# Moving the filler matmuls of a hybrid decoder layer: other fill counts, other eviction points, a later weight load

## The chip, the cores and the metric

The kernel runs on one core of a Trainium2 chip. A core has a matrix engine, TensorE (PE in the rows), and the engines VectorE (DVE), ScalarE (ACT) and GpSimd (POOL); SyncE (SP) issues most of the transfers. Each engine works through its own list of instructions in order, and they meet only at semaphores: an instruction waits until a counter has reached a value. Matmuls write to PSUM, which has eight banks, and another engine has to evict the result before the bank can be used again. The metric is the device time of one execution in microseconds (us); lower is better.

## The reference

Two layers are applied to 512 prompt positions and to 8 samples of 8 positions each, 576 rows of 1024 numbers, all in float32. In each layer:

```
h = rmsnorm(x, norm_g)
proj = h @ w_in          # split into lru_x, lru_z, nsa_q, nsa_kv, nsa_z, nsa_g, dn_qkv, dn_z, dn_a, dn_b, merge_g
out_lru = (rg_lru(causal_conv(lru_x))      * silu(lru_z)) @ w_lru_out
q, k = rope(rmsnorm(nsa_q)), rope(rmsnorm(k of nsa_kv))
out_nsa = ((compressed + selected + window attention)(q, k, v) * silu(nsa_z)) @ w_nsa_out
out_dn  = (rmsnorm(gated_delta(conv(dn_qkv)))             * silu(dn_z)) @ w_dn_out
merged = mg[0] * out_lru + mg[1] * out_nsa + mg[2] * out_dn      # mg = sigmoid(merge_g)
x = x + merged @ w_out
```

For the samples the attention also reads 1024 cached positions from pages that a page table names, and 512 window rows; recurrent states go in and come out.

## The kernel before

**Two kinds of PE work.** The dense work is the projection `h @ w_in`, the three output projections and the last one. It is written as a generator, `dense()` (L785), which yields one matmul at a time. It runs over UNITS (L195), in a fixed order; a unit is 128 columns by one half (288) of the rows. A unit of a `w_in` column block is eight steps (contraction over 1024), a unit "ow" of an output projection four. One step is one matmul of 128x288 and two records in the trace. The other kind is the dependent work: norms, the gated delta rule, transposes, attention. Each piece of it waits for another engine.

**How they are mixed.** The program order of PE is written by hand. `fill(n, end)` (L845) takes n steps of the dense stream, unless the stream has already reached `end`, and `dense_to(end)` (L851) takes all up to `end`. Units alternate between PSUM banks 0 and 1, so a unit may begin only when the unit two before it has been evicted (L792). Who evicts is part of the unit: ACT ("A") or DVE ("V"). The kinds in order are sm, lx, lz, dc, q, kv, nz, dz; then, from U_MG0, pairs of mg (a merge gate, eight steps, evicted by ACT with a Tanh) and ow (four steps, evicted by DVE). Columns U_MG0 to U_MG2 are the pairs of the first branch: 16 pairs, 192 steps. From q to U_MG0 there are 36 units, 288 steps.

**How the evictions are placed.** DVE and ACT run ahead of nothing: their lists hold evictions where `take_to(end)` or `take_before(name, count)` is called. The latter evicts all units that PE has completely issued before its count-th step of that name (`began`, L1821 for DVE, L1470 for ACT). Where such a call is missing, the units wait until the next one.

**Order of the stage in question.** Per layer: convolutions and the turned tails (lo_t); the norms "dn" and "dn_k" (squares on ACT, sums on PE at L862, logarithm and exponential on ACT, `broadcast` L875 on PE, product on DVE at L1836, bm_ok); the gated delta rule (L977 to L1154), which ends with the states of the samples: four heads, each two matmuls on PE (L1150), an addition and a masked copy on DVE; then the norms "o", "k" and "q" (L1156 to L1167), the rotation of keys and queries on DVE (L2051 to L2062), whose swapped rows GpSimd fetches, the transposes of keys and values to token order (kt_t, L1173), the block means, and the attention units of the prompt (L1198): 71 slots, in pairs. A pair issues two score matmuls (L1208); DVE takes the maximum (L2118), ACT the exponential (L1628) and the division (L1619); probabilities are turned on PE (L1234), copied by DVE or ACT, and multiplied with the values (L1221). 120 dense steps are spread over the slots. Behind that comes the attention of the samples (from L1266), with the second branch as its filler.

**Weights.** `w_in` is read into a ring of two slots (`ring`, semaphores w_in0 and w_in1), each of 256 columns; `owr` is such a ring for the output projections. `weights(n)` (L535) waits on SP until the slot's former content has been used up (pj), and issues the transfer. From U_MG0 a slot of the ring lasts for two mg and their ow: 48 steps. Slots 19 to 22 belong to the first branch; odd ones are on w_in1. SP's list is one queue: what waits there holds back all that is behind it. Before the page loads of the first two samples, SP waits for st_ok and dn_ok (L620, L621); dn_ok is given by DVE when the gated-delta output is complete, just before the rotations. A page load needs its number read from memory first.

**Start.** The rows x are loaded as four prompt tiles and two halves of the sample rows, and each has a semaphore but the sample rows share theirs with tile 3. ACT squares a tile (L1407), takes the root, DVE inverts it (L1720), ACT scales (L1418), PE turns, DVE multiplies with the gain (L1695).

## Time and profile before

| what | value |
|---|---|
| three runs, median | 1944.25 us (1944.09, 1944.25, 1951.2) |
| the profiled execution | 1951.2 us, span 1949.4 us |
| PE, matmul | 1905.1 us busy, 98% of the span |
| PE, weight loads | 1373.2 us, 70% |
| DVE / ACT / GpSimd | 750.3 / 510.1 / 88.4 us |
| DMA | 167.75 MB, 86 GB/s on average |
| granted clock of PE | 0.990 of full speed, mean |

The span runs from the first to the last instruction; the time of an execution holds a little more. Busy time of PE is summed over pipelined matmuls. The trace gives for each instruction its start, its duration, its line and, in square brackets, how long the engine had been idle before it and what released it. A row may stand for several instructions in a run (x8). Rows of a queue (SPq) tell when a transfer was issued and how long the issue took, not how long the transfer was; the time to landing is told apart.

### The profile page before, as it was taken

What the parts mean: (1) busy time and instruction counts of PE and PEld (TensorE: products, weight loads), DVE (VectorE), ACT (ScalarE), POOL (GpSimd) and SP (SyncE); (2) the same over time, 40 slices, a digit from 0 to 9 for tenths busy, and PEclk for the clock granted to TensorE, in tenths of its full rate; (3) what the DMA queues carried; (4) which work ended last, traced back from release to release, by engine and by line L of the source; (5) the groups of instructions that cost most, each with busy time, mean ns of one, the idle gap of its engine ahead of it and who ended that gap; (6) DMA issues with size and microseconds to landing.
All of it is one profiled execution on the core that took longest, in us unless ns stands there. A gap on an engine that the chain in (4) does not pass through costs nothing.

```text
span 1949.4 us, 29504 instructions
## 1 busy us (share of the span) xinstructions
PE 1905.1 (98%) x11822; PEld 1373.2 (70%) x11822; DVE 750.3 (38%) x1838; ACT 510.1 (26%) x1153; POOL 88.4 (5%) x132
## 2 busy tenths in 40 slices
PE   7999999999899999999999999999999999999999
PEld 5777788885655677777467777888756556777763
DVE  2549333313555343311125574342244544333110
ACT  3142302014366321100112332121134662111000
POOL 0000201011200000000000011010111000000000
PEclk9999999989999999999999999999899999999999
DMA  7222301112411155344042141020224112553501
GB/s 251 79 65 67 90 24 28 40 49 91 150 56 33 53 161 175 112 133 124 1 160 82 44 113 44 23 45 28 64 77 156 44 33 84 163 163 90 199 12 38
DMA packets 183007, 167.75 MB, mean 86 GB/s; under 512 B 48656, under 2 KB 174018, under 8 KB 182294
## 3 DMA queue, kind: packets, MB, share of 16 engines
q1 hardware_dynamic: 178644, 147.79, 25.1%
q0 software_dynamic: 4064, 18.03, 2.5%
q8 instruction: 93, 1.52, 0.3%
q14 instruction: 44, 0.36, 0.1%
q10 hardware_dynamic: 162, 0.05, 0.0%
HBM read 151.34 MB, written 21.71 MB: 89 GB/s over the span
## 4 chain that ended last, share of the span: by engine, by line
PE 93%; DVE 3%; ACT 2%; issue 1%; DMA 0%; ACTq 0%; DVEq 0%
PE PS L837 64%; PE PS L777 6%; PE PS L1208 2%; PE PS L1221 2%; PE PS L1039 2%; PE PS L1057 1%; PE PS L1059 1%; PE PS L1277 1%; PE PS L1128 1%; PE PS L943 1%; PE PS L1150 1%; PE PS L1362 1%; PE PS L1287 1%; PE PS L1071 1%; PE PS L883 1%
## 5 line engine op out<-in xcount | busy, mean ns | idle before, releaser
L837 PE MATMUL PS<-hT,ring 128*128 128x288 f32 x3968 | 1057.9, 412 | 8.2 <-DVE arena L1925 3.7
L837 PEld LDWEIGHTS PS<-hT,ring 128*128 128x128 f32 x3968 | 730.1, 191 | 223.4 <-issue 28.6
L837 PE MATMUL PS<-zs,owr 128*128 128x288 f32 x768 | 212.4, 415 | 10.4 <-DVE arena L1805 7.4
L837 PEld LDWEIGHTS PS<-zs,owr 128*128 128x128 f32 x768 | 144.7, 193 | 53.6 <-DVE arena L1805 8.3
L777 PEld LDWEIGHTS PS<-con,arena 128*128 128x128 f32 (+5 forms) x934 | 107.2, 139 | 70.6 <-issue 44.4
L777 PE MATMUL PS<-con,arena 128*128 128x128 f32 (+5 forms) x934 | 143.6, 279 | 13.0 <-DMA arena<-in_nsa_k_norm 11.3
L837 PE MATMUL PS<-arena 128*128 128x512 f32 (+1 forms) x320 | 124.8, 593 | 2.1 <-issue 2.1
L1466 ACT ACTIVATE sg<-PS 128x288 f32<-128x288 f32 x96 | 38.7, 403 | 301.3 <-PE PS L837 301.3
L1809 DVE SCALAR_TENSOR_TENSOR mpr<-sg,PS 128x288 f32<-128x288 f32 x64 | 29.1, 454 | 208.7 <-PE PS L837 206.1
L837 PEld LDWEIGHTS PS<-arena 128*128 128x128 f32 (+1 forms) x320 | 52.7, 179 | 71.1 <-issue 70.9
L1769 DVE SCALAR_TENSOR_TENSOR arena<-arena,par 128x512 f32<-128x512 f32 x192 | 99.5, 518 | 6.8
L2118 DVE CUSTOM_DVE_ANT_0 PS<-PS,con 128x128 f32<-128x128 f32 (+3 forms) x128 | 61.9, 506 | 67.9 <-PE PS L1208 67.8
L1628 ACT ACTIVATE arena<-PS,sm 128x128 f32<-128x128 f32 (+3 forms) x128 | 66.9, 525 | 75.6 <-DVE sm L2118 70.0
L1701 DVE TENSOR_TENSOR arena<-arena,PS 128x512 f32<-128x512 f32 (+3 forms) x70 | 43.5, 622 | 79.9 <-PE PS L1059 49.6
L1619 ACT ACTIVATE arena<-arena,sm 128x128 f32<-128x128 f32 (+3 forms) x128 | 64.7, 552 | 24.4 <-DVE sm L1695 24.4
L1695 DVE TENSOR_TENSOR arena<-PS,con 128x512 f32<-128x512 f32 (+3 forms) x66 | 39.8, 636 | 67.0 <-PE PS L1039 48.6
L1221 PE MATMUL PS<-arena 128*64 128x256 f32 x320 | 51.8, 404 | 3.0 <-DVE zs L1695 3.0
L1208 PE MATMUL PS<-arena 64*128 64x128 f32 (+3 forms) x256 | 51.8, 482 | 1.8 <-ACT arena L1628 1.8
L1817 DVE SCALAR_TENSOR_TENSOR arena<-PS,arena 128x512 f32<-128x512 f32 x18 | 12.5, 692 | 103.9 <-PE PS L837 97.2
L1059 PE MATMUL PS<-arena 64*64 64x64 f32 (+1 forms) x816 | 51.2, 218 | 0.0
L1057 PE MATMUL PS<-arena 64*64 64x64 f32 (+1 forms) x800 | 51.2, 221 | 0.0
L1057 PEld LDWEIGHTS PS<-arena 64*64 64x64 f32 x800 | 41.2, 134 | 10.8 <-DVE arena L1695 9.2
(283 smaller groups left out, 1693.3 us busy)
## 6 DMA issues: line engine op xcount, KB each, us to landing
ring<-in_w_in SPq DMA_DIRECT2D x54, 1024.0 KB, 5.3
arena<-in_cache_nsa_kv SPq DMA_DIRECT2D x128, 192.0 KB, 2.7
ring<-in_w_in SPq DMA_DIRECT2D x32, 256.0 KB, 3.8
arena<-in_state_nsa_win SPq DMA_DIRECT2D x32, 256.0 KB, 3.4
arena<-in_cache_nsa_kv SPq DMA_DIRECT2D x128, 64.0 KB, 1.8
arena<-in_w_out SPq DMA_DIRECT2D x4, 2048.0 KB, 9.8
out_win_sample<-in_state_nsa_win POOLq DMA_DIRECT2D x2, 4032.0 KB, 22.6
arena<-in_x_prompt SPq DMA_DIRECT2D x8, 512.0 KB, 8.6
```

The lines of the kernel that those rows point to most:

```text
L777: return nc.tensor.transpose(dst, src, ident[0:src.shape[0], 0:src.shape[0]])
L837: ins = mm(to, w, x, start=start, stop=stop, skip_group_check=True)
L1057: mm(new[0][m], Y[m, h, m], blocks(w[m], sz, 0), start=True, stop=True)
L1059: ins = mm(new[1][m], w[m, m], blocks(Y[m, h], sz, 1), start=True, stop=True)
L1208: mm(PS[:, 4 + g, 0:q0 + P], qk7[m, r, q0:q0 + P], qk7[m, 5 + br, 0:q0 + P], start=True, stop=True).then_inc(s["a_s"], 1)
L1221: ins = mm(PS[g * HD:(g + 1) * HD, 7, rp * 2 * P:(rp + 1) * 2 * P], ktok[:, kb, col:col + HD], pTring[j % 2][:, g * 2 * P:(g + 1) * 2 * P] ...
L1619: A(p, p, ACT.Copy, scale=sm8[:, 7, u % 8:u % 8 + 1]).then_inc(s["a_n"], 1)
L1628: A(pring[slot % PRING][:, 0:width], PS[:, 4 + slot % 2, 0:width], ACT.Exp, scale=-1.0, bias=sm8[:, 0, k:k + 1], accum_out=sm8[:, 1, k:k + ...
L1695: return V.tensor_tensor(dst, a, b, ALU.mult)
L1701: return V.tensor_tensor(dst, a, b, ALU.subtract)
L1769: ins = stt(out=d, in0=e, scalar=w(j), in1=d, op0=ALU.mult, op1=ALU.add)
L2118: V.tensor_tensor_reduce(out=raw, in0=raw, in1=C("causal")[:, 3 * P - q0:4 * P], scale=-1.0, scalar=-NEG, op0=ALU.add, op1=ALU.min, accum_ ...
```

## The change

Six edits, in both layers where they stand in the layer loop:

1. Prompt tile 3 and the sample rows signal x_in2, the semaphore of tile 2, instead of x_in3, so tile 2 waits for all of them (64). ACT scales tiles 0, 1 and 2 in one call, which squares all three before it scales the first. DVE inverts the three roots before it handles the parameters and turned rows.
2. `fill` takes more steps around the norms "dn" and "dn_k", "o", "k" and "q", before the rotated keys are used and between the transposes.
3. SP issues ring slot 21 and the third load of `owr` behind the page loads of the first two samples instead of ahead of the wait for st_ok and dn_ok.
4. ACT evicts what has been issued before the tenth broadcast ahead of the SiLU of the gates.
5. DVE gets a call `take_to(u0 + U_MG0)` ahead of the last wait for bm_ok (these units are evicted by ACT or long done).
6. DVE's five `take_before("kt_t", ...)` calls within the rotations are gone.

The dense stream itself is as before, only where its steps stand differs. The semaphore list loses x_in3.

```diff
--- before.py
+++ after.py
...
@@ -281,7 +281,7 @@
 i_wm i_x i_xm f_mm f_u f_v f_w m_mm u_mm f_m q_w q_s q_n q_oe b_gl b_pe b_so b_vt
 b_vn b_vm b_sn dn_ok mg_ok v_chain a_chain small_in sm_in ln_ok xr_in xs_out wo_in st_ok kvo_ok
 """.split()
-WHOLE = "x_in0 x_in1 x_in2 x_in3 w_in0 w_in1 ow_in0 ow_in1 pj pa pv xr_in xs_out v_chain a_chain"
+WHOLE = "x_in0 x_in1 x_in2 w_in0 w_in1 ow_in0 ow_in1 pj pa pv xr_in xs_out v_chain a_chain"
 PER_LAYER = dict(
     par_in=192, lrow_in=48, par_t=1, ssq_ok=1, x_ps=1, rt_ok=5, rr_ok=5, xn_ok=5, x_t=9, sq_ok=19, ms_ok=5, rstd_ok=5,
     h_ok=9, lam_ok=1, lh_t=1, u_ok=4, lgp=8, lg=8, at_ok=1, lt_ok=1, lq_ok=1, lru_ok=1, lc_ok=1, lc_in=1, lo_t=2,
@@ -507,10 +507,10 @@
         def _(sp):
             sp.dma_start(con[:, 0:NFIRST], dram["con"][:, 0:NFIRST]).then_inc(s["con_id"], 16)
             for k in range(4):
-                sp.dma_start(xr[k], dram["x_prompt"][0, k * P:(k + 1) * P, :]).then_inc(s[f"x_in{k}"], 16)
+                sp.dma_start(xr[k], dram["x_prompt"][0, k * P:(k + 1) * P, :]).then_inc(s[f"x_in{min(k, 2)}"], 16)
             x_s = dram["x_sample"].rearrange("b t c -> (b t) c")
             for f in range(2):
-                sp.dma_start(xr[4][f * T_S:(f + 1) * T_S], x_s[:, f * 512:(f + 1) * 512]).then_inc(s["x_in3"], 16)
+                sp.dma_start(xr[4][f * T_S:(f + 1) * T_S], x_s[:, f * 512:(f + 1) * 512]).then_inc(s["x_in2"], 16)
 
             def small_weights(l):
                 w_in = at_layer("w_in", l).rearrange("a (j p) c -> p (a j) c", p=P)
@@ -615,15 +615,13 @@
                 out_weights(l * NO + 1)
                 weights(l * NS + 19)
                 weights(l * NS + 20)
-                weights(l * NS + 21)
-                out_weights(l * NO + 2)
                 sp.wait_ge(s["st_ok"], past["st_ok"] + 1)
                 sp.wait_ge(s["dn_ok"], past["dn_ok"] + 1)
                 cached_keys(0)
                 window_keys(0)
                 cached_values(0)
                 window_values(0)
-                for g in (22, 23, 24):
+                for g in (21, 22, 23, 24):
                     weights(l * NS + g)
                     out_weights(l * NO + g - 19)
                 sp.wait_ge(s["a_p"], past["a_p"] + N_UNIT)
@@ -961,16 +959,16 @@
                 ins.then_inc(s["lo_t"], 1)
 
                 pe.wait_ge(s["lo_ok"], past["lo_ok"] + 3)
-                fill(4, u0 + U_MG0)
+                fill(8, u0 + U_MG0)
                 square_sums(past, "dn", "sum", dsq[:, 0:4])
-                fill(4, u0 + U_MG0)
+                fill(8, u0 + U_MG0)
                 square_sums(past, "dn_k", "sum", dsq[:, 4:8])
-                fill(6, u0 + U_MG0)
+                fill(12, u0 + U_MG0)
                 for norm, n in (("dn", 0), ("dn_k", 4)):
                     for h in range(2):
-                        fill(3, u0 + U_MG0)
+                        fill(5, u0 + U_MG0)
                         broadcast(past, norm, dsq[:, n], h)
-                fill(4, u0 + U_MG0)
+                fill(8, u0 + U_MG0)
                 pe.wait_ge(s["bm_ok"], past["bm_ok"] + 4)
                 pe.wait_ge(s["gb_ok"], past["gb_ok"] + 1)
                 n_iw = n_ix = 0
@@ -1154,21 +1152,21 @@
                             fill(4, u0 + U_MG0)
 
                 pe.wait_ge(s["b_sn"], past["b_sn"] + DN_H)
-                fill(2, u0 + U_MG2)
+                fill(6, u0 + U_MG2)
                 square_sums(past, "o", "sum", dc[:, 4:8])
-                fill(4, u0 + U_MG2)
+                fill(8, u0 + U_MG2)
                 square_sums(past, "k", "sum2", rs7[:, 4:7])
-                fill(6, u0 + U_MG2)
+                fill(8, u0 + U_MG2)
                 square_sums(past, "q", "sum2", rs7[:, 0:4])
-                fill(8, u0 + U_MG2)
+                fill(12, u0 + U_MG2)
                 for norm, roots in (("o", dc[:, 4]), ("k", rs7[:, 4]), ("q", rs7[:, 0])):
                     for h in range(2):
-                        fill(3, u0 + U_MG2)
+                        fill(5, u0 + U_MG2)
                         broadcast(past, norm, roots, h)
                 dense_to(u0 + U_MG0)
                 pe.wait_ge(s["bm_ok"], past["bm_ok"] + 10)
 
-                fill(16, u0 + U_MG2)
+                fill(32, u0 + U_MG2)
                 pe.wait_ge(s["qk_ok"], past["qk_ok"] + 1)
                 for k, (t, n) in enumerate(TILES):
                     if k >= 2:
@@ -1180,7 +1178,7 @@
                         ins = turn(flat[0:n, c * P:(c + 1) * P], src)
                     step("kt_t")
                     ins.then_inc(s["kt_t"], 1)
-                    fill(4, u0 + U_MG2)
+                    fill(6, u0 + U_MG2)
 
                 pe.wait_ge(s["kt_e"], past["kt_e"] + NTILE)
                 for k in range(4):
@@ -1401,7 +1399,7 @@
                 past = so_far(l)
                 for k in tiles:
                     if l == 0:
-                        act.wait_ge(s[f"x_in{min(k, 3)}"], 16 if k < 3 else 48)
+                        act.wait_ge(s[f"x_in{min(k, 2)}"], 16 if k < 2 else 64)
                     else:
                         act.wait_ge(s["pv"], taken((l - 1) * N_ALL + U_WO + 2 * k + (2 if k < 4 else 1), "V"))
                     link(A(dump[:, 0:xr[k].shape[1]], xr[k], ACT.Square, accum_out=ssq[:, k:k + 1]))
@@ -1420,8 +1418,7 @@
             parameter_rows(act, 0)
             act.wait_ge(s["con_id"], 16)
             link(A(dump[:, 0:1], C("eps"), ACT.Sqrt))
-            rows_scaled(0, (0, 1))
-            rows_scaled(0, (2,))
+            rows_scaled(0, (0, 1, 2))
             rows_scaled(0, (3,))
             rows_scaled(0, (4,))
             for l in range(DEPTH):
@@ -1598,6 +1595,7 @@
                 root_of("o", dc[:, 4])
                 root_of("k", rs7[:, 4])
                 root_of("q", rs7[:, 0])
+                take_before("bc_ok", 10)
                 take_to(u0 + U_MG0)
                 act.wait_ge(s["pa"], taken(u0 + U_MG0, "A"))
                 A(zs[:, 8:12], zs[:, 8:12], ACT.Silu).then_inc(s["silu_ok"], 1)
@@ -1732,13 +1730,11 @@
                             PS[:, 2, :].rearrange("p (c f t) -> p c f t", c=4, f=2),
                             gains.rearrange("p (f c) -> p c f", f=2).unsqueeze(3).to_broadcast([P, 4, 2, n])).then_inc(s["h_ok"], 1)
 
-            row_root(0, 0)
-            row_root(0, 1)
+            for k in range(3):
+                row_root(0, k)
             parameters(0)
-            turned_rows(0, 0)
-            row_root(0, 2)
-            turned_rows(0, 1)
-            turned_rows(0, 2)
+            for k in range(3):
+                turned_rows(0, k)
             row_root(0, 3)
             for l in range(DEPTH):
                 past = so_far(l)
@@ -2045,6 +2041,7 @@
                     ins.then_inc(s["bm_ok"], 1)
                 for h in range(2):
                     times_roots("q", h, qk7[:, 0:4], prm("qn")).then_inc(s["bm_ok"], 1)
+                take_to(u0 + U_MG0)
                 dve.wait_ge(s["bm_ok"], past["bm_ok"] + 10)
                 dve.wait_ge(s["silu_ok"], past["silu_ok"] + 4)
                 mul(zs[:, 8:12], zs[:, 8:12], dc[:, 0:4]).then_inc(s["dn_ok"], 1)
@@ -2052,14 +2049,8 @@
                     dve.wait_ge(s[landed_rows], past[landed_rows] + 64)
                     x, y = qk7[:, n:m], rs7[:, n:m]
                     link(mul(y, y, rep(C("sin"), m - n)))
-                    if n == 0:
-                        take_before("kt_t", 2)
                     link(mul(x, x, rep(C("cos"), m - n)))
-                    if n == 0:
-                        take_before("kt_t", 3)
                     add(x, x, y).then_inc(s["qk_ok"], 1)
-                    take_before("kt_t", 1 if n else 4)
-                take_before("kt_t", 5)
                 dve.wait_ge(s["qk_ok"], past["qk_ok"] + 2)
                 link(V.memset(kcp[:], 0.0))
                 for g in range(KV):
```

Lines of the changed kernel are two to nine lower than those of before from the first edit on; L837 becomes L835, L1805 L1801, L777 L775.

**PE, first layer, up to the first transposes of keys and values (L777, waits qk_ok).** hT,ring is a step of a mg unit, zs,owr one of an ow unit; pv is DVE's evictions, pa ACT's. Before:

```order
L837 MATMUL PS<-zs,owr 128x288 [waits bm_ok]
L837 MATMUL PS<-zs,owr 128x288
L837 MATMUL PS<-hT,ring 128x288 [waits pa]
L837 MATMUL PS<-hT,ring 128x288 x7
L837 MATMUL PS<-zs,owr 128x288 [waits pv]
L837 MATMUL PS<-zs,owr 128x288 x3
L837 MATMUL PS<-hT,ring 128x288 [waits pa]
L837 MATMUL PS<-hT,ring 128x288
L777 MATMUL PS<-con,arena 128x128 [waits qk_ok]
L777 MATMUL PS<-con,arena 128x128 x5
L837 MATMUL PS<-hT,ring 128x288 x4
L777 MATMUL PS<-con,arena 128x128 x6
```

and after the change:

```order
L835 MATMUL PS<-zs,owr 128x288 [waits pv]
L835 MATMUL PS<-zs,owr 128x288 x3
L835 MATMUL PS<-hT,ring 128x288 [waits pa]
L835 MATMUL PS<-hT,ring 128x288 x7
L835 MATMUL PS<-zs,owr 128x288 [waits pv]
L835 MATMUL PS<-zs,owr 128x288 x3
L775 MATMUL PS<-con,arena 128x128 [waits qk_ok]
L775 MATMUL PS<-con,arena 128x128 x5
L835 MATMUL PS<-hT,ring 128x288 [waits w_in1,pa]
L835 MATMUL PS<-hT,ring 128x288 x5
L775 MATMUL PS<-con,arena 128x128 x6
L835 MATMUL PS<-hT,ring 128x288 x2
```

Before, 16 steps stand between the last norm and the first transposes; afterwards 32 (the last 16 of them are shown), and the step behind the first transposes waits for w_in1, slot 21.

**SP, first layer, from ring slot 17 to the first page.** ring is a slot of w_in, owr one of the output projection, pgt the page table. Before:

```order
L552 DMA ring<-in_w_in 128x8x256 [waits pj] x2
L568 DMA owr<-in_w_lru_out 128x4x256 x2
L552 DMA ring<-in_w_in 128x8x256 [waits pj] x3
L568 DMA owr<-in_w_lru_out 128x4x256 [waits pj]
L585 TENSOR_LOAD pgt [waits dn_ok,st_ok]
L585 ISA x2
L592 ISA
L592 DMA arena<-in_cache_nsa_kv 128x384
```

and after the change:

```order
L552 DMA ring<-in_w_in 128x8x256 [waits pj] x2
L568 DMA owr<-in_w_lru_out 128x4x256 x2
L552 DMA ring<-in_w_in 128x8x256 [waits pj] x2
L585 TENSOR_LOAD pgt [waits dn_ok,st_ok]
L585 ISA x2
L592 ISA
L592 DMA arena<-in_cache_nsa_kv 128x384
```

One of three ring loads and the owr load behind them have moved to behind the pages, windows and values, to the place where slot 22 stood alone.

**DVE, first layer, the rotations.** arena,con of 128x1728 is the three key blocks with the tables of cosine and sine, 128x2304 the four query blocks; arena<-sg,PS is the eviction of an ow unit. Before:

```order
L1695 TENSOR_TENSOR zs<-zs,arena 128x2304 [waits silu_ok,bm_ok]
L1695 TENSOR_TENSOR arena<-arena,con 128x1728 [waits nk_sw]
L1695 TENSOR_TENSOR arena<-arena,con 128x1728 [waits v_chain]
L1698 TENSOR_TENSOR arena<-arena 128x1728 [waits v_chain]
L1805 SCALAR_TENSOR_TENSOR arena<-sg,PS 128x288 [waits pa,pj] x2
L1695 TENSOR_TENSOR arena<-arena,con 128x2304 [waits nq_sw]
L1695 TENSOR_TENSOR arena<-arena,con 128x2304 [waits v_chain]
L1698 TENSOR_TENSOR arena<-arena 128x2304 [waits v_chain]
L1805 SCALAR_TENSOR_TENSOR arena<-sg,PS 128x288 [waits pa,pj]
L2064 MEMSET kcp 128x32 [waits qk_ok]
```

and after the change:

```order
L1693 TENSOR_TENSOR zs<-zs,arena 128x2304 [waits silu_ok,bm_ok]
L1693 TENSOR_TENSOR arena<-arena,con 128x1728 [waits nk_sw]
L1693 TENSOR_TENSOR arena<-arena,con 128x1728 [waits v_chain]
L1696 TENSOR_TENSOR arena<-arena 128x1728 [waits v_chain]
L1693 TENSOR_TENSOR arena<-arena,con 128x2304 [waits nq_sw]
L1693 TENSOR_TENSOR arena<-arena,con 128x2304 [waits v_chain]
L1696 TENSOR_TENSOR arena<-arena 128x2304 [waits v_chain]
L2055 MEMSET kcp 128x32 [waits qk_ok]
L2058 TENSOR_REDUCE kcp<-arena 64x16 [waits v_chain] x2
L2059 TENSOR_SCALAR kcp<-kcp 128x32 [waits v_chain]
L1801 SCALAR_TENSOR_TENSOR arena<-sg,PS 128x288 [waits pa,pj,v_chain]
L1801 SCALAR_TENSOR_TENSOR arena<-sg,PS 128x288 [waits pa,pj] x4
```

The evictions between the two rotations and behind them have moved to behind the block means (kcp).

## Rows read from the trace of the kernel before

**Rows 1.** The page, busy time and costliest groups: busy, mean ns, idle before.
```profile
PE 1905.1 (98%) x11822; PEld 1373.2 (70%) x11822; DVE 750.3 (38%) x1838; ACT 510.1 (26%) x1153; POOL 88.4 (5%) x132
L837 PE MATMUL PS<-hT,ring 128*128 128x288 f32 x3968 | 1057.9, 412 | 8.2 <-DVE arena L1925 3.7
```

**Rows 2.** Timeline of PE, norms to rotation: start, us, engine, line, idle and releaser.
```profile
488.75 1.24 PE L837 MATMUL PS<-zs,owr 128*128 128x288 f32 x4 [1.53 <-DVE arena L1836]
...
497.56 4.21 PE L837 MATMUL PS<-zs,owr 128*128 128x288 f32 x8 [3.69 <-DVE arena L1805]
```

**Rows 3.** Timeline of PE, a block of 16 dense steps.
```profile
189.06 7.93 PE L837 MATMUL PS<-hT,ring 128*128 128x288 f32 x32
```

**Rows 4.** Start: timeline of ACT and PE; the transfers of the sample rows.
```profile
6.76 1.06 ACT L1407 ACTIVATE arena<-arena 128x1024 f32<-128x1024 f32 x1
...
9.51 2.17 ACT L1418 ACTIVATE arena<-arena,rsd 128x1024 f32<-128x1024 f32 x2
...
17.42 1.18 PE L837 MATMUL PS<-hT,arena 128*32 128x288 f32 x16 [0.85 <-DVE hT L1695]
...
L513 SPq DMA_DIRECT2D arena<-in_x_sample x2: 584/892/1201, 3.1 to 3.7; - x2
...
DMA to landing us min/median/max: 7.4/7.8/8.2
```

**Rows 5.** Timeline, states of the samples, first and last of four heads.
```profile
442.85 1.98 PE L1150 MATMUL PS<-arena 64*128 64x512 f32 x4
...
456.91 3.18 PE L837 MATMUL PS<-hT,ring 128*128 128x288 f32 x12
457.08 1.22 DVE L1698 TENSOR_TENSOR arena<-arena,PS 128x1024 f32<-128x1024 f32 x1 [2.83 <-PE PS L1150]
```

**Rows 6.** Timeline of ACT, a load of a function table.
```profile
460.48 1.28 ACT L1479 ACT_TABLE_LOAD   x1
```

**Rows 7.** Timeline of DVE and PE, rotations and first transposes.
```profile
491.21 3.94 DVE L1695 TENSOR_TENSOR arena<-arena,con 128x1728 f32<-128x1728 f32 x2
...
497.06 0.45 DVE L1805 SCALAR_TENSOR_TENSOR arena<-sg,PS 128x288 f32<-128x288 f32 x1
...
502.18 5.14 DVE L1695 TENSOR_TENSOR arena<-arena,con 128x2304 f32<-128x2304 f32 x2
...
503.15 0.82 PE L777 MATMUL PS<-con,arena 128*128 128x128 f32 x6
...
512.13 0.18 DVE L2068 TENSOR_SCALAR kcp<-kcp 128x32 f32<-128x32 f32 x1
```

**Rows 8.** Timeline of SP's queue, and the landing of that ring load.
```profile
511.70 18.42 SPq L592 DMA_DIRECT2D arena<-in_cache_nsa_kv  x16
...
549.78 0.51 SPq L552 DMA_DIRECT2D ring<-in_w_in  x1
...
ring<-in_w_in SPq DMA_DIRECT2D x1, 1024.0 KB, 6.5
```

**Rows 9.** Stretches: us, busy PE, PEld, DVE, ACT, POOL; clock, DMA, GB/s.
```profile
428.00:430.00 2.00, 2.00 (x11) 2.00 (x11) 0.00 (x0) 0.00 (x0) 0.00 (x0) 0.50 0.00 0
494.00:496.00 2.00, 0.00 (x0) 0.00 (x0) 1.97 (x2) 0.32 (x1) 0.00 (x0) 0.99 0.00 0
...
502.00:504.00 2.00, 2.00 (x11) 1.65 (x10) 2.00 (x2) 0.00 (x0) 0.00 (x0) 0.80 0.00 0
```

**Rows 10.** Attention of the prompt: timeline, and slot 36 to end, L837 alone.
```profile
521.81 0.49 PE L1208 MATMUL PS<-arena 64*128 64x128 f32 x4
...
587.30 0.92 PE L1208 MATMUL PS<-arena 64*128 64x384 f32 x4 [0.29 <-ACT arena L1628]
...
641.07 1.13 PE L1208 MATMUL PS<-arena 64*128 64x512 f32 x4
...
645.38 0.19 ACT L1628 ACTIVATION_READ_ACCUMULATOR arena<-PS,sm 128x1 f32 x1
...
583.47:669.42 85.95, 35.68 (x135) 24.05 (x134) 1.00 0.07 20
```

More of the change, by code:

```diff
@@ L274 @@
 LAYER_SEMS = """
-x_in0 x_in1 x_in2 x_in3 par_in lrow_in w_in0 w_in1 ow_in0 ow_in1 par_t ssq_ok x_ps rt_ok rr_ok xn_ok x_t sq_ok ms_ok rstd_ok h_ok pj pa pv lam_ok lh_t u_ok lgp
+x_in0 x_in1 x_in2 par_in lrow_in w_in0 w_in1 ow_in0 ow_in1 par_t ssq_ok x_ps rt_ok rr_ok xn_ok x_t sq_ok ms_ok rstd_ok h_ok pj pa pv lam_ok lh_t u_ok lgp
 lg at_ok lt_ok lq_ok lru_ok lc_ok lc_in lo_t lo_ok gt_t gt_ok gs_ok bc_ok nk_sw nq_sw qk_ok kt_t kt_e vc_mm
```

## The prediction, as it was put down before the changed kernel had run

> **What bounds the kernel now.** I read the page first: TensorE (PE) is busy 98% of the span, and most of it is one line, L837, the dense matmuls of the two projection streams [rows 1]. A busy share of 98% says that only a wait can be won, some 44 us in all, and the next view, the list of PE's instructions in order of time, says where such waits stand. Around the change there are two per layer: 1.53 us behind VectorE (DVE) when the last norm is applied, and 3.69 us behind DVE's rotation of the keys [rows 2]. Everything else there is covered by `fill`, which slips dense matmuls between the dependent ones. So the kernel is a fixed amount of PE work plus what fill fails to cover, and a change of the fill counts adds no work and removes none: it moves work, and is to be judged by the holes it leaves and closes. One dense step (a matmul of 128x288, two records in the trace) costs about 0.49 us: 16 of them in 7.93 us [rows 3].
>
> **What the counts move.** Ahead of the gated-delta part the fills grow from 30 to 56 steps: 26 steps more. The norms behind it grow from 38 to 64: 26 more. The places up to the attention units grow from 16+20 to 32+30: 26 more. The first stream, up to U_MG0, has 288 steps and the schedule before asks for 272 of them ahead of the last wait for the states, so with 26 more it runs dry 10 steps early. The second, up to U_MG2, has 192. Before, 62 are gone when the attention units begin and 120 are spread over 36 of their slots; now 130 are gone and 62 are left, which lasts to slot 36 of 71. So 68 steps, 33 us, leave the attention.
>
> **Start, +1.9 us, once.** ScalarE (ACT) now scales tiles 0, 1 and 2 in one go, and tile 2's arrival is on a semaphore that also counts tile 3 and both halves of the sample rows. The later half is issued at 3.7 us and lands 8.2 us later, at 11.9 [rows 4]. The square of tile 2 (1.06 us) ends near 13.2, and only then can the two scalings begin that began at 9.51; three tiles then pass DVE at about 1.4 us each, and dense work, which started at 17.42, starts at about 19.3. Bounds: 0 if the rows are there in time, 3 if they land as their issue ends.
>
> **States, +1.2 us per layer.** Each of four heads takes a 1.98 us pair of matmuls and a fill of 4, 4.05 us in all, and DVE adds 1.22 us after each [rows 5]. With the stream dry, heads 2 and 3 run bare and PE waits 1.3 us for DVE's last addition: 12.3 us instead of 16.1, so of the 4.9 us of work that left only 3.7 come back.
>
> **ACT's tables, +2.1 us per layer.** Merge-gate units, whose eviction is a Tanh, now lie between the norms' logarithms. The order of ACT shows four more table loads, 1.28 us each [rows 6]. The second gate unit must wait for the first one's Tanh: ACT gets there after four squares and a load, some 9 us behind the last state, PE at 7. Between 0 (if ACT is early) and 5 (all loads on the path) I take 2.1.
>
> **DVE's rotation, +7.0 us per layer.** Let T be the moment at which PE passes the wait for the last norm (488.75 before). PE may not start a unit before the one two ahead of it is evicted, and the units of the kind "ow" are evicted by DVE. Before, DVE evicted two between the rotation of keys and that of queries, at 497.06 [rows 7], and PE was held 3.69 us. Those calls are gone. DVE now does the product, both rotations and the block means without a break: 8.3 us (488.75 to 497.06) and 9.7 us (502.18 to 512.3, less an eviction of 0.45), so it evicts at T+18.4. PE has 16 steps until it is blocked, 7.8 us: it idles 10.7 us instead of 3.7.
>
> **Slot 21 of the weights, +18.6 us per layer.** This is the largest term. Slots hold two units of columns, 48 steps. Before, slot 21 was issued before the cached pages, and PE first used it in the attention. Now PE has spent 96 steps, both slots 19 and 20, by the first key transposes, and the very next dense step waits for w_in1, slot 21. SyncE's queue (SP) has put it behind the wait for dn_ok and behind 34 transfers. Those are paced by their issue: 16 pages take 18.42 us to issue, and from the first page to the next ring load it is 38.1 us [rows 8]. dn_ok comes with DVE's product at T+2.5, the first page number takes about 1.2 (18.42 over 16), the 34 issues 38.1, and the ring load lands 6.5 us after its issue: T+48.3. PE arrives at T plus 14.4 (to 503.15 before), less 3.7, plus 16 steps (7.8), plus the hold of 10.7 and a transposition block of 0.7: T+29.8. Idle 18.6 us. Bounds: 16 with the fastest landing and issues a microsecond shorter, 21 if the load shares the engines with the three behind it. A longer hold by DVE would be hidden here, since the arrival of slot 21 hangs on dn_ok alone.
>
> **The clock, +2.4 us per layer.** After the 3.69 us in which PE did nothing, its granted clock went from 0.99 to 0.50 of full speed, 1.2 of 2.4 GHz, and was back during 502 to 504 [rows 9], so about 5 us of work ran at half speed. That loss is already in the rotation's hold of before. The wait for slot 21 is a second such idle stretch, and I price it the same. The Trainium skill, "TensorE: Matmul & The Clock Gate", section "HAM oscillation", says that a wait for a transfer can cost the engine its clock, so that what follows starts slow. The trace agrees by the row just read, where the wait was for DVE; by a reading in which only the idle time counts the sum would be 4.8 us lower for both layers.
>
> **The attention without cover, +13.2 us per layer.** From slot 36 to the end of the stage 85.95 us pass, 35.68 of them dense work [rows 10]; PE's own work is thus about 50. Without fill, a pair of slots cannot be shorter than its round trip: scores, DVE's maximum, ACT's exponential, next scores. At width 384 a pair that had three steps of fill still waited 0.29 us in 3.83, so I take 3.6. At width 512 it is 4.5 from the scores at 641.07 to the end of the second exponential at 645.57; I take 4.6. Six intervals of the first and seven of the second, 0.5 for the change of query tile and 12.1 for the tail (4.5 to the last exponential, 1.8 to normalise, 5.8 for four turns and values and the product) give 66.4 us. So 19.6 of 32.8 us come back. Bounds: 50 if PE never waits, 86 if nothing comes back; 58 to 71 is what the two round trips allow.
>
> **Sum.** 1.2 + 2.1 + 7.0 + 18.6 + 2.4 + 13.2 = 44.5 us per layer, 89.0 for both, and 1.9: 90.9 us. The profiled execution took 1951.2 us with a span of 1949.4, and becomes 2042; the median of the three runs is 1944.25, 7 us lower, and becomes **2035**. The per-layer bounds add to about -12 and +14, which gives 2010 to 2064 for this case. The wait of 1.53 us stays, since it is DVE's last product and no fill stands between.
>
> **Rivals.** (1) *The clock falls in the bare attention.* Against it: the engine keeps 70% of its time busy there, and no wait is over 2 us. For it: from 428 to 430 the clock was at 0.50 although PE was busy without a break, on matmuls of 16 columns [rows 9], so being busy is not enough. All of the 50 us at half speed would make the stage 100 instead of 66 us, 34 more per layer; if half of it is hit, 2035 + 34 = 2069. (2) *Slot 21 is in time*, because SP passes its 34 issues much faster when PE is idle or because dn_ok comes early. Against it: both rotations hang on the same norms, and the issues took as long in their two halves. It gives back 2 x (18.6 + 2.4): 1993. (3) *Not slower.* If DVE got to its evictions before PE is blocked and slot 21 lay in the ring, the longer fills would close 1.53 + 3.69 and the 2.4 of slow clock in each layer: 1944 - 15 + 2 = 1931. It decides from the point at which DVE's order has an eviction between the two rotations; it has none. The Trainium skill, "Perfetto Trace Analysis", section "Matmul Optimizations", asks for matmuls back to back in batches, and longer fills are that; the waits named above do not hang on the length of a batch. (4) *The counts change nothing*, because the stream blocks and catches up: 1944 to 1950.
>
> **How the numbers follow.** Forecast 0.79, (1) 0.08, (2) 0.08, (3) 0.03, (4) 0.02. The range reaches from the forecast's lower bound a little into (2) and upwards a little into (1): 2006 to 2066. About 0.5% (10 us) is what a measurement can tell from no change. Slower takes the forecast, (1) and (2), 0.95; within 0.5% (4), 0.02; faster (3), 0.03.
>
> **What would show it.** In the profile after: dense work starting near 19; PE idle before a dense matmul of zs by about 10.7 us, released by DVE's eviction; then idle about 18.6 us with a transfer of w_in as releaser, once per layer, with the clock at 0.50 behind each; PE idle before L1206 in nearly every pair of the last 13, released by ACT; slots 36 to the end in 66 us. If the idle time on w_in is under 5 us, the term that carries the forecast is wrong; if the attention shows no idle time, the last one is.

## The result, and the profile after

The changed kernel takes 2048.5 us (median of four timed runs, 2038.2 to 2051.8) against 1944.2 of the kernel before: 1.0515 times as long, 95% interval 1.0478 to 1.0554. The forecast was 2035, its range 2006 to 2066. The profiled execution takes 2039.3 us with a span of 2037.5, which is 88.1 more than the span before; the sum had 90.9.

From the page of the changed kernel, the answer to [rows 1] (busy time; then line, operation, count, busy time and mean ns, idle time in front and its releasers):

```profile
PE 1914.2 (94%) x11822; PEld 1380.1 (68%) x11822; DVE 750.2 (37%) x1838; ACT 520.8 (26%) x1161; POOL 88.2 (4%) x132
...
L835 PE MATMUL PS<-hT,ring 128*128 128x288 f32 x3968 | 1056.7, 413 | 51.9 <-DMA ring<-in_w_in 34.8
...
L835 PE MATMUL PS<-zs,owr 128*128 128x288 f32 x768 | 210.2, 415 | 20.7 <-DVE arena L1801 20.7
```

PE has the same number of matmuls and is busy 9 us longer. Everything else is idle time. Ahead of the dense matmuls of hT it went from 8.2 to 51.9 us, 34.8 of it on a transfer for which they didn't wait before, and ahead of those of zs there are 20.7 us on DVE's eviction. Where they lie, the timeline of PE tells (start, duration, line, tile, and in brackets the idle time in front and what ended it; rows of the first layer, and one of the second):

```profile
20.68 1.18 PE L835 MATMUL PS<-hT,arena 128*32 128x288 f32 x16 [0.78 <-DVE hT L1693]
...
470.91 4.59 PE L835 MATMUL PS<-hT,ring 128*128 128x288 f32 x12 [1.39 <-DVE arena L1696]
...
481.48 1.24 PE L835 MATMUL PS<-hT,ring 128*128 128x288 f32 x4 [1.76 <-ACT sg L1463]
...
516.27 2.21 PE L835 MATMUL PS<-hT,ring 128*128 128x288 f32 x8 [1.54 <-DVE arena L1832]
...
534.67 4.17 PE L835 MATMUL PS<-zs,owr 128*128 128x288 f32 x8 [10.37 <-DVE arena L1801]
...
562.01 5.10 PE L835 MATMUL PS<-hT,ring 128*128 128x288 f32 x12 [16.70 <-DMA ring<-in_w_in]
...
648.40 0.92 PE L1206 MATMUL PS<-arena 64*128 64x384 f32 x4 [0.27 <-ACT arena L1626]
652.23 0.92 PE L1206 MATMUL PS<-arena 64*128 64x384 f32 x4 [1.62 <-ACT arena L1626]
...
681.46 1.57 PE L1206 MATMUL PS<-arena 64*128 64x512 f32 x4 [2.46 <-ACT arena L1626]
...
717.33 1.96 PE L1285 MATMUL PS<-arena,con 128*32 128x128 f32 x64 [0.84 <-issue]
...
1569.85 4.66 PE L835 MATMUL PS<-hT,ring 128*128 128x288 f32 x12 [18.07 <-DMA ring<-in_w_in]
```

Read it with T' = 516.27, the moment at which PE passes the wait for the last norm; before it was 488.75 [rows 2]. The hold by DVE is 10.37 us instead of 3.69, the wait for slot 21 is 16.70 and in the second layer 18.07, and from slot 36 (648.40) on eight of the fourteen pairs of scores wait for the exponential, by 0.27 to 2.46 us. The stage ends at 717.33 instead of 669.42.

The two producers: first DVE's timeline,

```profile
534.16 0.45 DVE L1801 SCALAR_TENSOR_TENSOR arena<-sg,PS 128x288 f32<-128x288 f32 x1
```

then the timeline of SyncE's queue,

```profile
520.22 17.23 SPq L592 DMA_DIRECT2D arena<-in_cache_nsa_kv  x16
...
556.40 0.51 SPq L552 DMA_DIRECT2D ring<-in_w_in  x1
```

and the view of transfers for the load issued at 556.40 (size, us to landing):

```profile
ring<-in_w_in SPq DMA_DIRECT2D x1, 1024.0 KB, 5.5
```

DVE evicts 17.9 us behind T'. The first page is issued at T'+3.95, the ring load 36.2 us later, and it lands 5.5 us behind its issue, at T'+45.7. The stretches (us, busy PE, its granted clock, DMA):

```profile
548.00:550.00 2.00, 0.00 (x0) 0.72 0.58 201
562.00:564.00 2.00, 1.99 (x4) 0.50 1.09 386
566.00:568.00 2.00, 2.00 (x13) 1.00 0.39 135
664.00:668.00 4.00, 4.00 (x16) 0.62 0.00 0
668.00:672.00 4.00, 4.00 (x16) 0.53 0.02 4
648.40:717.33 68.93, 56.57 (x304) 0.93 0.06 17
```

The clock falls to half during the wait and is back at 566. It also falls at 664, in the bare attention, where no wait was over 2.5 us; the forecast had left that to a rival.

### The profile page after: what moved, and what is told of

It is laid out like the page before. It is cut to its first block, busy times and chain, and to the rows that moved or that the text cites. A ratio compares the mean times of both kernels' runs of the same rounds, so it can differ in the third digit from the quotient of the medians.

```text
span 2037.5 us, 29510 instructions
## 1 busy us (share of the span) xinstructions
PE 1914.2 (94%) x11822; PEld 1380.1 (68%) x11822; DVE 750.2 (37%) x1838; ACT 520.8 (26%) x1161; POOL 88.2 (4%) x132
## 4 chain that ended last, share of the span: by engine, by line
PE 88%; DVE 3%; SPq 3%; issue 3%; ACT 2%; DMA 1%; ACTq 0%; DVEq 0%
PE PS L835 61%; PE PS L775 5%; PE PS L1206 2%; SPq L585 1%; PE PS L1037 1%; PE PS L1219 1%; PE PS L1055 1%; PE PS L1057 1%; PE PS L1275 1%; PE PS L1126 1%; PE PS L941 1%; PE PS L1285 1%; PE PS L1360 1%; PE PS L1148 1%; DVE PS L2109 1%
## 5 line engine op out<-in xcount | busy, mean ns | idle before, releaser
L835 PE MATMUL PS<-hT,ring 128*128 128x288 f32 x3968 | 1056.7, 413 | 51.9 <-DMA ring<-in_w_in 34.8
L835 PEld LDWEIGHTS PS<-hT,ring 128*128 128x128 f32 x3968 | 734.0, 191 | 267.9 <-issue 58.3
L835 PE MATMUL PS<-zs,owr 128*128 128x288 f32 x768 | 210.2, 415 | 20.7 <-DVE arena L1801 20.7
L835 PEld LDWEIGHTS PS<-zs,owr 128*128 128x128 f32 x768 | 145.8, 193 | 65.8 <-DVE arena L1801 21.6
L775 PE MATMUL PS<-con,arena 128*128 128x128 f32 (+5 forms) x934 | 146.1, 283 | 16.4 <-DMA arena<-in_nsa_k_norm 10.5
L775 PEld LDWEIGHTS PS<-con,arena 128*128 128x128 f32 (+5 forms) x934 | 109.2, 142 | 76.4 <-issue 44.2
L835 PE MATMUL PS<-arena 128*128 128x512 f32 (+1 forms) x320 | 124.8, 593 | 2.1 <-issue 2.1
L1805 DVE SCALAR_TENSOR_TENSOR mpr<-sg,PS 128x288 f32<-128x288 f32 x64 | 29.1, 454 | 208.7 <-PE PS L835 206.0
L835 PEld LDWEIGHTS PS<-arena 128*128 128x128 f32 (+1 forms) x320 | 52.7, 179 | 71.1 <-issue 70.9
L1206 PE MATMUL PS<-arena 64*128 64x128 f32 (+3 forms) x256 | 53.7, 497 | 20.7 <-ACT arena L1626 20.2
L1801 DVE SCALAR_TENSOR_TENSOR arena<-sg,PS 128x288 f32<-128x288 f32 x32 | 14.5, 454 | 142.1 <-PE PS L835 122.1
```

The lines of the kernel that those rows point to most:

```text
L775: return nc.tensor.transpose(dst, src, ident[0:src.shape[0], 0:src.shape[0]])
L835: ins = mm(to, w, x, start=start, stop=stop, skip_group_check=True)
L1206: mm(PS[:, 4 + g, 0:q0 + P], qk7[m, r, q0:q0 + P], qk7[m, 5 + br, 0:q0 + P], start=True, stop=True).then_inc(s["a_s"], 1)
```

## The experiments

All are timed beside the kernel before on the same chip. That kernel's median was 1948.9 beside the first four, 1946.7 beside the next four and 1950.3 beside the last four. "Profiled" is the one execution whose trace is read.

### Undoing the two waits, one by one and together

**Slot 21 back in its place.**

```diff
                 weights(l * NS + 20)
+                weights(l * NS + 21)
+                out_weights(l * NO + 2)
                 sp.wait_ge(s["st_ok"], past["st_ok"] + 1)
...
-                for g in (21, 22, 23, 24):
+                for g in (22, 23, 24):
```

> The changed kernel with slot 21 of the weights and slot 2 of the output weights issued ahead of the waits for st_ok and dn_ok again, nothing else undone. Theory (SyncE's queue holds the slot back; PE waits 16.7 and 18.1 us for it, and 2 to 3 us of half clock follow each): both waits on w_in are gone, the 10.4 us hold by DVE's eviction stays, and the profiled execution falls from 2039 by about 39 to 2000. Rival (the wait only moves to slot 22, which is still behind the pages): a new wait of 10 us or more on w_in later in the stage, 2020 to 2039.

Measured: 1999.4 us, ratio 1.0257 (1.0238 to 1.0277), profiled 1999.4. In its timeline of PE no dense matmul waits for a transfer any more, and the hold stands as it was:

```profile
532.35 4.16 PE L837 MATMUL PS<-zs,owr 128*128 128x288 f32 x8 [10.36 <-DVE arena L1803]
```

So the late slot costs 40 us by the profiled executions, 2039.3 and 1999.4, and the wait doesn't move to slot 22. By the medians it is 49, 2048.5 and 1999.4: the four executions of this run all have a mean clock of 0.985, those of the changed kernel lie between 0.970 and 0.978.

**Only DVE's evictions between the rotations back** (the five `take_before("kt_t", ...)` lines).

> The changed kernel with only VectorE's evictions between the rotations put back. Theory (slot 21's landing hangs on dn_ok alone, so whatever PE gains ahead of it is waited for there): DVE's hold falls from 10.4 to about 1 us, the wait on w_in grows from 16.7 to 27 to 29 us, and the time stays, 2036 to 2041. Rival (the two waits are independent and add): 2 x (9.5 + 2) less, 2017.

Measured: 2044.7 us, ratio 1.0479 (1.0454 to 1.0504), whose interval overlaps that of the changed kernel. PE's timeline:

```profile
526.98 2.21 PE L835 MATMUL PS<-zs,owr 128*128 128x288 f32 x8 [0.79 <-DVE arena L1801]
...
564.71 4.90 PE L835 MATMUL PS<-hT,ring 128*128 128x288 f32 x12 [29.05 <-DMA ring<-in_w_in]
```

The hold is gone, and 12 us more are waited for slot 21. Behind the last norm the dense work of slot 21 starts at T'+46.5 here and at T'+45.7 in the changed kernel: PE's arrival doesn't matter.

**Both back.**

> Both undone: slot 21 early and the evictions between the rotations. Theory: no wait on w_in, DVE's hold about 0.5 to 1 us, first scores of the attention 40 us behind the last norm instead of 70.6, so 30 to 32 us per layer come back: about 1977. Against the run with the slot alone put back that is 23 us more, although the evictions alone are worth nothing. Rival (the effects add as they stand, nothing for the evictions): 2000.

Measured: 1981.1 us, ratio 1.0158 (1.0138 to 1.0178). The same five lines that were worth nothing alone are worth 18 us once slot 21 is in time (23 expected; the profiled execution, 1986.6, was the longest of its four, and shows waits of 0.78 at DVE and none on w_in).

### The other way round: each edit alone in the kernel before

**The fill counts alone.**

> The kernel before with the fill counts of the change and nothing else. Theory: as both undone, without the start (3.3 us, once) and without the two added calls, which take evictions that are taken at about the same place anyway: 1974 profiled. So the counts alone cost 22 us: 1.4 and 1.8 per layer at states and tables and 13 in the attention without cover, less 3 of the hold by DVE and 2 of slow clock that they close. Rival (the counts cost nothing, the stream catches up): 1951 or less.

Measured: 1983.7 us, ratio 1.0174 (1.0154 to 1.0193): the counts alone cost 35 us, not 22. The theory fell short in at least two places. A second wait for a gate's Tanh stands in PE's timeline,

```profile
497.30 2.62 PE L837 MATMUL PS<-hT,ring 128*128 128x288 f32 x6 [2.76 <-ACT sg L1466]
```

and the clock is at half behind the states, where the kernel before keeps it (stretches: us, busy PE, clock, DMA; the last row is from the last norm to the end of the stage):

```profile
468.00:471.00 3.00, 3.00 (x7) 0.50 0.15 56
471.00:474.00 3.00, 3.00 (x11) 0.50 1.01 370
...
519.43:689.78 170.35, 154.57 (x806) 0.98 0.23 72
```

The wait costs 5.5 us in both layers together. The six dense steps behind the states take 6.13 us in the first layer and 4.59 in the second, where 3.0 is the full pace: 4.7 more. The remaining 3 of the 13 us aren't told apart.

**ScalarE's added call on top of the counts.**

```diff
                 root_of("q", rs7[:, 0])
+                take_before("bc_ok", 10)
                 take_to(u0 + U_MG0)
```

> The counts alone (1984 measured, 1985.3 profiled) and ScalarE's added call, which takes the merge-gate evictions ahead of the last broadcasts. Theory: the second wait for a gate's Tanh (2.76 us per layer in the counts alone, absent from the changed kernel) goes: 5.5 less, 1978. So one line of the change helped. Rival (the wait is turned into another, or the difference was the clock): within 2 us of 1984, with a wait of 2 to 3 us on sg still there.

Measured: 1978.5 us, ratio 1.0149 (1.0125 to 1.0172), 5.2 less than the counts alone. The two ran on different chips and their intervals overlap by a little, so the time by itself doesn't settle it; the timeline does, where the wait of 2.76 is gone from both layers and the same six records have no bracket. The forecast of the run was 5.5. This line of the change helped.

```profile
494.42 1.62 PE L837 MATMUL PS<-hT,ring 128*128 128x288 f32 x6
```

**SyncE's order alone.**

> The kernel before with only SyncE's order of the change: slot 21 and its output weights behind the first two samples' pages. Theory: with the counts of before PE needs slot 21 only 34 steps into the attention, some 60 us behind the last norm, and the slot lands 48 behind it: no wait on w_in, 1947 to 1951 as before. So the move costs only where the counts bring the use forward. Rival (the move costs by itself, through later slots or the shared transfer engines): 10 us or more, 1960 to 1985.

Measured: 1947.6 us, ratio 0.9992 (0.9977 to 1.0007). Nothing. The move that costs 40 us or more in the changed kernel costs nothing in the one before. Here PE first needs the slot 34 steps into the attention, 61 us behind the last norm (547.97 less 486.85), where the changed kernel needs it 29 us behind; the transfer is issued 43.4 us behind the last norm (530.24 less 486.85) and lands 5.6 us later.

**DVE's missing evictions alone.**

> The kernel before with only VectorE's evictions between the rotations left out. Theory: VectorE evicts 18.4 us behind the last norm instead of 8.3, PE is held about 13.5 us instead of 3.7 after ten steps, and with slot 21 in time nothing hides it: 2 x 9.8 more, 1970. Rival (the attention's fill, which now starts later, takes it back): under 5 us, 1950 to 1955.

Measured: 1969.6 us, ratio 1.0111 (1.0086 to 1.0135), 22.8 more. The row of PE's timeline that answers to the second of [rows 2]:

```profile
505.31 4.21 PE L837 MATMUL PS<-zs,owr 128*128 128x288 f32 x8 [13.27 <-DVE arena L1805]
```

13.27 instead of 3.69, 9.58 per layer. The attention's fill gives none of it back.

**Only the counts behind the states.**

> The kernel before with only the larger fill counts behind the states (the norms of o, k and q, the 32 ahead of the keys' turns and the 6 between them); those of the gated-delta norms as before. Theory: 52 of the 68 steps leave the attention, so its cover ends some twelve pairs before the end instead of eighteen; the stage loses about 9 per layer, the hold by VectorE closes from 3.7 to 0.8 and its slow clock goes, ACT's tables cost 3 to 4: about 1970, so a good half of the 35 us that the counts cost. Rival (nearly all of the cost is in the uncovered attention, and its last pairs are the dear ones): 1978 or more.

Measured: 1973.6 us, ratio 1.0125 (1.0101 to 1.0148), 23 of the 35. The total is within 4 us of the theory, its parts don't fit: the hold is gone altogether, and the wait for ACT is 6.64, twice what I expected. PE's timeline:

```profile
480.93 6.59 PE L837 MATMUL PS<-hT,ring 128*128 128x288 f32 x16 [6.64 <-ACT sg L1466]
```

ACT's timeline over the same time:

```profile
475.15 1.28 ACT L1603 ACT_TABLE_LOAD   x1
476.45 2.12 ACT L1603 ACTIVATE zs<-zs 128x2304 f32<-128x2304 f32 x1
478.48 2.11 ACT L1604 ACTIVATE zs<-zs 128x2304 f32<-128x2304 f32 x1
480.49 0.39 ACT L1466 ACTIVATE sg<-PS 128x288 f32<-128x288 f32 x1
```

The dear part isn't the table load but what stands behind it in ACT's list: two Silu over 2304 columns, 4.2 us, ahead of the Tanh for which PE waits.

Two edits have no run of their own, the start (1) and DVE's added call (5). The start is read from the trace. Both back differs from the counts with ACT's call by these two alone, and their ratios, 1.0158 and 1.0149, have overlapping intervals: beside the 3.3 us of the start no effect of DVE's call is seen.

### Where the cover of the attention lies

**The counts alone, with the 62 remaining steps spread over all slots** (`spread(62, ...)` for `spread(120, ...)`).

> The counts alone, but the 62 steps that are left spread over all 36 even slots of the attention (62 in place of 120 in the spread), so each pair has one or two instead of three or four and then none. Theory: the last 18 pairs idle 13 to 14 us per layer when bare, and 0.84 us of cover in each takes back 7 to 8 of that; the early pairs have shorter round trips and give up 0 to 4: about 1972. The half clock in the stage should be rarer. Rival (early pairs were as tight, so what is gained late is lost early): 1984.

Measured: 1971.1 us, ratio 1.0109 (1.0086 to 1.0132), 12.6 less. From the last norm to the end of the stage, in the view of stretches, beside the 170.35 of the counts alone above:

```profile
516.85:680.66 163.81, 151.52 (x807) 1.00 0.23 68
```

6.5 us less in this layer (5.9 in the second): idle time falls from 15.8 to 12.3 and, for the same matmuls, busy time from 154.6 to 151.5 at a mean clock of 1.00 instead of 0.98. So in the first layer about half of what thin cover brings is the clock that it keeps. It doesn't always keep it: in the second layer the clock falls once, behind a wait of 1.84 us for ACT (stretches of PE):

```profile
1558.00:1560.00 2.00, 2.00 (x6) 0.50 0.00 0
```

### Faster than both

**Removing the waits that stood there before.** The forecast said that 1.53 and 3.69 us per layer are idle.

```diff
-                pe.wait_ge(s["bm_ok"], past["bm_ok"] + 10)
-                fill(16, u0 + U_MG2)
+                fill(22, u0 + U_MG2)
+                pe.wait_ge(s["bm_ok"], past["bm_ok"] + 10)
                 pe.wait_ge(s["qk_ok"], past["qk_ok"] + 1)
...
                 mul(zs[:, 8:12], zs[:, 8:12], dc[:, 0:4]).then_inc(s["dn_ok"], 1)
+                take_to(next(u for u in range(gone[0], (l + 1) * N_ALL) if UNITS[u % N_ALL][3] == "V") + 1)
```

> The kernel before with three lines: PE's wait for the last norm (bm_ok 10) moved behind the fill that follows it, that fill 22 steps instead of 16, and one eviction by VectorE right behind the output norm's product, ahead of the rotation of the keys. Theory: the waits of 1.53 and 3.69 us and the half clock behind the second go; at most 1 us of wait for qk_ok is left: 2 x 6 to 7 less, 1936 where before is 1949. Rival (the six steps are missed at the attention's end, or the wait moves whole to qk_ok): within 3 us of before.

Measured: 1934.3 us, ratio 0.9926 (0.9908 to 0.9944), against 1946.7. In PE's timeline there isn't a gap between the norms and the transposes:

```profile
493.94 2.10 PE L837 MATMUL PS<-zs,owr 128*128 128x288 f32 x8
495.88 4.04 PE L837 MATMUL PS<-hT,ring 128*128 128x288 f32 x16
499.76 0.82 PE L777 MATMUL PS<-con,arena 128*128 128x128 f32 x6
```

DVE's timeline shows the early eviction, ahead of the rotation of the keys:

```profile
493.04 0.45 DVE L1804 SCALAR_TENSOR_TENSOR arena<-sg,PS 128x288 f32<-128x288 f32 x1
493.41 3.94 DVE L1694 TENSOR_TENSOR arena<-arena,con 128x1728 f32<-128x1728 f32 x2
```

**And three steps at the last query tile** (`if qt == 3: fill(3, u0 + U_MG2)` ahead of the wait for z_o).

> The faster kernel (the wait for the last norm behind the fill, 22 steps, one earlier eviction; 1934) and three dense steps ahead of the wait for the last query tile (1.49 us idle per layer). Theory: the wait goes, 2 x 1.4 less: 1931.5. Rival (the scores behind it wait instead): 1934, with the idle time on L1207.

Measured: 1930.4 us, ratio 0.9900 (0.9882 to 0.9917), where the kernel before ran at 1950.3. It is faster than both kernels. The wait is gone; the row of the values has no bracket in PE's timeline. How much of the 3.9 us between the two medians is these three steps isn't told, since they come from different chips and the intervals overlap:

```profile
620.83 0.65 PE L1222 MATMUL PS<-arena 128*64 128x256 f32 x4
```

**Dense steps between the narrow matmuls.** In [rows 9] the clock is at 0.50 at 428 with PE busy.

```diff
+                            if h < DN_H - 1:
+                                fill(2, u0 + U_MG0)
                         step("b_pe")
                         ins.then_inc(s["b_pe"], 1)
-                        fill(4, u0 + U_MG0)
+                        fill(2, u0 + U_MG0)
```

> The kernel before with two dense steps behind each of the first three heads of the 128x16 matmuls (L1128) and two behind the last instead of four behind the last. Theory (the clock falls because matmuls of 16 columns keep too little of the array busy, although PE never waits): with dense work between them the clock stays at 1.00, and the 10 to 12 us at half speed per layer give back half: 2 x 5 less, 1939. Rival (the clock falls for something that lies ahead of them, or all the same): within 3 us of before.

Measured: 1945.1 us, ratio 0.9989 (0.9969 to 1.0009), with runs from 1937.0 to 1957.2. Not settled. In the profiled execution the clock still falls, later, during the last head's matmuls (stretches of PE):

```profile
428.00:430.00 2.00, 2.00 (x19) 1.00 0.00 0
430.00:432.00 2.00, 2.00 (x15) 0.95 0.00 0
432.00:434.00 2.00, 2.00 (x10) 0.50 0.00 0
```

Two of the twelve executions took 1937 us at a mean clock of 0.998, which none of the 41 executions of the kernel before reached (0.995 at most); their traces aren't kept, so whether the fall was absent there isn't shown. The four steps more also move the second stream: PE then waits 2.84 us for ACT at the first gate, and the hold of 3.69 is gone. So the median doesn't measure the clock alone, and what starts the fall isn't told apart by this run.

## Where the prediction held and where it failed, point by point

| term, us per layer | forecast | first layer | second layer |
|---|---|---|---|
| start, once | 1.9 | 3.3 | |
| PE waits at the states | 1.3 | 1.39 | 1.38 |
| ACT's tables | 2.1 | 1.76 | 1.76 |
| hold by DVE, beyond 3.69 | 7.0 | 6.68 | 6.67 |
| slot 21 | 18.6 | 16.70 | 18.07 |
| slow clock behind slot 21 | 2.4 | 2.1 | 1.7 |
| slot 36 to the end | 66.4 | 68.9 | 67.7 |
| the layer, to its samples | 44.5 | 44.6 | 40.2 |

That the first layer comes to 44.6 where 44.5 was forecast is in part luck: slot 21 cost 1.9 less and the bare attention 2.5 more.

**Slot 21** was the term that carried the forecast, and it held: the landing was said for T+48.3 and came at T'+45.7, the arrival for T+29.8 and came at T'+29.0 (562.01 less 16.70, less 516.27). The issues took 36.2 instead of 38.1 us and the load 5.5 instead of 6.5. That DVE's longer hold is hidden behind it was said as well, and two runs bear it out: nothing alone, 18 us with the slot in time. Rivals (2), (3) and (4) are excluded by the timeline.

**The hold by DVE** held within 0.4 us, as did the waits at the states. The two stretches of the forecast, 8.3 and 9.7, add up to 18.0 and not to its 18.4; with the eviction itself, 0.45, they do, and PE went on at T'+18.40. ACT's tables came at 1.76, but the working was too simple: the other two runs show 2.76 more at the second gate without ACT's added call, and 6.64 with another phase. The forecast took the gate to wait for loads; it waits for whatever ACT has in its list ahead of the Tanh.

**The start** was mis-sized: 3.3 instead of 1.9. It lay just outside the bounds given, 0 to 3. The scalings began at 12.74, a little earlier than expected, but from there to the dense work it took 7.9 us, where the forecast had 6.1. DVE took 5.5 us for the three tiles (15.16 to 20.63) and not 4.2, since it waits for PE's turns between their halves (DVE's timeline, the last of the six):

```profile
19.94 0.69 DVE L1693 TENSOR_TENSOR hT<-PS,par 128x512 f32<-128x512 f32 x1 [0.16 <-PE PS L775]
```

In the kernel before the interval is 7.9 as well, 9.51 to 17.42 [rows 4], but other work lies in it: there it holds the square and the root of tile 2.

**The clock** is the step that failed. The forecast priced it once, behind the wait for slot 21, at 2.4; that much happened (5.10 us for six steps, which take 3.0 at the pace of [rows 3]). It left out that the clock also falls where the cover is taken away: behind the bare states (4.59 us for six steps in the first layer, 3.18 in the second) and in the bare attention, 664 to 672 and 682 to 685 in the first layer, 1696 to 1699 in the second. In another execution, the run with only the evictions back, it lasts from 681 to 698 (stretches of PE):

```profile
684.00:690.00 6.00, 5.67 (x20) 0.50 0.00 0
690.00:696.00 6.00, 4.53 (x15) 0.50 0.00 1
```

So rival (1) is true in part: stretches of 3 to 17 us, not half of the stage. It is most of why the stage took 68.9 and not 66.4. The two intervals between scores that lie in 664 to 672 took 4.81 and 4.72 us where the forecast took 3.6, 2.3 us more together; the other pairs, with the change of query tile, come within 0.5 of the sum, and the tail took 12.75 instead of 12.1. That the pairs are bound by the round trip held, though the sign named for it, idle time in nearly every pair, was seen in eight of fourteen. The clock is also a part, with ACT's second wait, of why the counts alone cost 35 us where I put 22.

The Trainium skill, "TensorE: Matmul & The Clock Gate", section "HAM oscillation", tells of the wait for a transfer, the form that the forecast used. The same page of the Trainium skill, section "A second HAM failure mode", tells of another kernel in which frequent short idle times between groups of matmuls make the clock go back and forth. The bare attention agrees with that: waits of 0.3 to 2.5 us, and 0.53 at 668.

**From the profiled execution to the median.** The sum fits the profiled execution within 3 us, yet the median of the timed runs is 13.5 above the forecast. I took the 7 us by which the runs before lay below their profiled execution over to the changed kernel. There it was the reverse: its executions took 2038, 2044, 2048, 2049 and 2052 us at mean granted clocks of 0.978, 0.974, 0.972, 0.971 and 0.970, and the profiled one, at 0.978, was among the best clocked. The time follows the clock, run by run. In which stretches the longer executions lost it isn't shown, since only the profiled one has its trace kept. The bare attention alone doesn't explain the spread: the run with slot 21 back has it too and stayed between 1998.9 and 2000.6.

**The second layer** cost 4.4 less than the first. 3.3 of that lies on the 128x16 matmuls, a place that the change doesn't touch, where the half clock lasts longer or shorter from one layer and execution to the next; so it is luck. From their start to that of the matmuls of 64x64 behind them (L1141, dense steps between) the kernel before took 16.5 us in the first layer and 18.1 in the second, the changed one 16.5 and 14.9.

## What to carry to other kernels

Fill steps are a stock: taken earlier, they close a wait only if that wait isn't set by something else, and each is missing at the end. When a count is changed, follow the stream to three places: the next buffer that it asks for (is its transfer ahead of the queue's waits?), the next eviction (is it ahead of the long operations in that engine's list?), and the stage where it now runs out. Two waits in a row don't add where the later one ends at a time of its own, as the landing of slot 21 did: mend that one first, or nothing moves.

## What the runs showed of the hardware

Dependent work without cover costs twice: the idle time, and a granted clock at half for 3 to 17 us at a time although no idle stretch is over 2.5 us. The spread copy of the same steps kept the clock at 1.00 in the first layer and lost it for some 3 us in the second. The clock also falls while PE is busy without a break, on matmuls of 128x16: in every kept trace once per layer, for 7 to 14 us. Executions of the one unchanged kernel lie between 1944 and 1955 us at mean clocks from 0.995 to 0.990. How much of that lies on these matmuls isn't shown, as the half clock behind the wait of 3.69 us varies too: some 7 us in the kernel before, some 3 in the run of SyncE's order alone. With two dense steps after every eight of those matmuls the fall came some 4 us later in the execution that has a trace.
